# The experts' stage: chunks that cross the unit boundary, spare units that take half of a pair, and an inner loop for TensorE

### What is the reference?

```python
def moe_ffn(h, w_router, w_g, w_u, w_d):
    ...
    top_v, top_i = lax.top_k(logits, TOP_K)
    gates = jax.nn.softmax(top_v, axis=-1)
    flat_e = top_i.reshape(-1)
    order = jnp.argsort(flat_e)
    tok = order // TOP_K
    xs = hf[tok]
    sizes = jnp.bincount(flat_e, length=N_EXPERTS).astype(jnp.int32)
    g = lax.ragged_dot(xs, w_g, sizes)
    u = lax.ragged_dot(xs, w_u, sizes)
    y = lax.ragged_dot(jax.nn.silu(g) * u, w_d, sizes)
    y = y * gates.reshape(-1)[order][:, None].astype(y.dtype)
    return jnp.zeros_like(hf).at[tok].add(y).reshape(b, t, d)
```

### Which lines change?

- Chunk stream: the order of the chunks is changed so that the first two gate/up steps of the next unit belong to the stream of the unit before. Loads, ScalarE's and VectorE's splits of those chunks come among the last down products. The first unit's four are done ahead of the loop.
- Result: y is copied out at the end of its own unit, in one copy by ScalarE, where before each of two engines copied half in the unit after. The buffers lose their first unit.
- Spare units: the routing phase counts tiles, pairs and units for each expert, and as many pairs as there are spare units, from the first pair on, are made into two single units. VectorE has some 20 more small steps for this.
- TensorE's unit body: each step issues the first 7 of 8 contraction pieces of tile 0 ahead of the If on the second tile. Steps 0 to 3 are written out, steps 4 to 13 are an inner loop of five turns of two steps.

The core of the diff (VectorE's order, left out, mirrors ScalarE's):

```diff
-                step(nc.vector.tensor_reduce(nb[:, :], ind[:, :, :], AX.X, ALU.add))
+                step(nc.vector.tensor_reduce(tiles[:, :], ind[:, :, :], AX.X, ALU.add))
+                step(nc.vector.tensor_tensor(ind[:, :, :], bc(tiles[:, :], NE), c("pref2").unsqueeze(1).to_broadcast([P, NE, NE]), ALU.is_ge))
+                step(nc.vector.tensor_reduce(pairs[:, :], ind[:, :, :], AX.X, ALU.add))
+                step(nc.vector.tensor_tensor(units[:, :], tiles[:, :], pairs[:, :], ALU.subtract))
+                step(nc.vector.tensor_tensor_scan(end[:, :], c("ones")[:, 0:NE], pairs[:, :], 0.0, ALU.mult, ALU.add))
+                step(nc.vector.tensor_reduce(par[:, 0:1], units[:, :], AX.X, ALU.add))
+                step(nc.vector.tensor_scalar(par[:, 0:1], par[:, 0:1], -1.0, float(NUNIT), ALU.mult, ALU.add))
+                step(nc.vector.tensor_tensor(want[:, :], end[:, :], pairs[:, :], ALU.subtract))
+                step(nc.vector.tensor_tensor(want[:, :], par[:, 0:1].to_broadcast([P, NE]), want[:, :], ALU.subtract))
+                step(nc.vector.tensor_scalar(want[:, :], want[:, :], 0.0, None, ALU.max))
+                step(nc.vector.tensor_tensor(want[:, :], want[:, :], pairs[:, :], ALU.min))
+                step(nc.vector.tensor_tensor(nb[:, :], units[:, :], want[:, :], ALU.add))
+                step(nc.vector.tensor_tensor(pairs[:, :], pairs[:, :], want[:, :], ALU.subtract))
                 step(nc.vector.tensor_tensor_scan(end[:, :], c("ones")[:, 0:NE], nb[:, :], 0.0, ALU.mult, ALU.add))
                 step(nc.vector.tensor_tensor(start[:, :], end[:, :], nb[:, :], ALU.subtract))
+                step(nc.vector.tensor_scalar(par[:, :], pairs[:, :], float(UNIT), None, ALU.mult))
                 step(nc.vector.tensor_tensor(t[:, :, :], ps[:, 1, 0:NX * NE].rearrange("p (n e) -> p n e", e=NE),
-                                             start[:, :].unsqueeze(1).to_broadcast([P, NX, NE]), ALU.add))
+                                             par[:, :].unsqueeze(1).to_broadcast([P, NX, NE]), ALU.subtract))
+                step(nc.vector.tensor_scalar(over[:, :, :], t[:, :, :], float(P), None, ALU.is_ge))
...
+                step(nc.vector.tensor_scalar(want[:, :], start[:, :], float(UNIT), None, ALU.mult))
+                step(nc.vector.tensor_tensor(t[:, :, :], ps[:, 1, 0:NX * NE].rearrange("p (n e) -> p n e", e=NE),
+                                             want[:, :].unsqueeze(1).to_broadcast([P, NX, NE]), ALU.add))
+                step(nc.vector.scalar_tensor_tensor(out=t[:, :, :], in0=over[:, :, :], scalar=float(P), in1=t[:, :, :],
+                                                    op0=ALU.mult, op1=ALU.add))
...
-                nc.vector.tensor_scalar(R["slot"][:, :, :], slotf[:, :, :], float(UNIT), None, ALU.add).then_inc(slots, 1)
+                nc.vector.tensor_copy(R["slot"][:, :, :], slotf[:, :, :]).then_inc(slots, 1)
...
         def gu_chunk(q, j):
 
-            return 2 * q + j if q < 2 else 4 + 3 * (q - 2) + j
+            if q >= NP:
+                return FIRST + (NCH - 5, NCH - 3, NCH - 2, NCH - 1)[2 * (q - NP) + j]
+            return 2 * q + j if q < 2 else FIRST + 3 * (q - 2) + j
 
         def dn_chunk(q):
 
-            return 6 + 3 * q if q < NP - 2 else NCH - NP + q
+            return FIRST + (3 * q + 2 if q < NP - 2 else (NCH - 6, NCH - 4)[q - NP + 2])
...
+
+                def load(b, e, n, p, part):
+                    sp.wait_ge(split, b * NCH + (n + 1))
+                    w = packed[bass.ds(e, 1), p, :, part * 2048:(part + 1) * 2048].rearrange("a p n -> p (a n)")
+                    sp.dma_start(wst[:, slot(n), :], w).then_inc(wl[slot(n)], 16)
+
+                e0 = sp.value_load(R["expert"][0:1, 0:1], min_val=0, max_val=NE - 1)
+                for q in range(2):
+                    for j in range(2):
+                        load(0, e0, gu_chunk(q, j), q, j)
...
                     e = sp.value_load(R["expert"][0:1, bass.ds(b, 1)], min_val=0, max_val=NE - 1)
-                    for q in range(NP + 2):
-                        if q < NP:
-                            for j in range(2):
-                                load(gu_chunk(q, j), q, j)
-                        if q >= 2:
-                            load(dn_chunk(q - 2), q - 2, 2)
+                    for q in range(1, NP - 1):
+                        for j in range(2):
+                            load(b, e, gu_chunk(q + 1, j), q + 1, j)
+                        load(b, e, dn_chunk(q - 1), q - 1, 2)
+                    following = sp.value_load(R["expert"][0:1, bass.ds(b + 1, 1)], min_val=0, max_val=NE - 1)
+                    load(b, e, dn_chunk(NP - 2), NP - 2, 2)
+                    load(b, following, gu_chunk(NP, 0), 0, 0)
+                    load(b, e, dn_chunk(NP - 1), NP - 1, 2)
+                    load(b, following, gu_chunk(NP, 1), 0, 1)
+                    for j in range(2):
+                        load(b, following, gu_chunk(NP + 1, j), 1, j)
...
+                    pool.wait_ge(yev, b + 2)
                     pool.dma_start(ys_b[bass.ds(b, 1)].rearrange("a i p d -> p (a i) d"), y[:, :, :]).then_inc(yst, 16)
                     pool.wait_ge(yst, b * 16 + 16)
                     pool.sem_inc(yfree, 1)
-                pool.wait_ge(yev, 2 * NUNIT + 2)
-                pool.dma_start(ys_b[NUNIT].rearrange("i p d -> p i d"), y[:, :, :]).then_inc(yst, 16)
                 pool.wait_ge(rl, 16 * (NUNIT + 1))
-                pool.wait_ge(yst, 16 * (NUNIT + 1))
...
 
-                    def gate_up(q, tiles):
-                        pe.wait_ge(split, b * NCH + (RING + gu_chunk(q, 1) + 1))
-                        for i in range(tiles):
-                            if i == 1:
-                                pe.wait_ge(alr, b * NP + (q + 1))
-                            t = slice(i * P, (i + 1) * P)
-                            for k in range(KD):
-                                for j, (xx, w) in enumerate(((xh, guh), (xh, gul), (xl, guh))):
-                                    x = nc.tensor.matmul(ps[:, 2 * (q % 2) + i, :], xx[:, k, t], w[:, q % 2, k, :],
-                                                         start=(k == 0 and j == 0), stop=(k == KD - 1 and j == 2))
-                        x.then_inc(gud, 1)
-
-                    def turn_product(q, tiles):
-                        pe.wait_ge(prod, b * NP + (q + 2))
+                    def gate_up(q, i, k0, k1):
+                        t = slice(i * P, (i + 1) * P)
+                        for k in range(k0, k1):
+                            for j, (xx, w) in enumerate(((xh, guh), (xh, gul), (xl, guh))):
+                                x = nc.tensor.matmul(ps[:, 2 * (q % 2) + i, :], xx[:, k, t], w[:, q % 2, k, :],
+                                                     start=(k == 0 and j == 0), stop=(k == KD - 1 and j == 2))
+                        return x
+
+                    def turn_product(q, at, tiles):
+                        pe.wait_ge(prod, at + (q + 2))
                         for i in range(tiles):
                             for c in range(2):
                                 x = nc.tensor.transpose(ps[:, 2 * (q % 2) + 1, (2 * i + c) * P:(2 * i + c + 1) * P], a[:, q % 2, i, c, :], ident)
                         x.then_inc(tr, 1)
 
-                    def down(q, tiles):
-                        pe.wait_ge(alr, b * NP + (q + 3))
-                        pe.wait_ge(split, b * NCH + (RING + dn_chunk(q) + 1))
+                    def down(q, at, chunk, tiles):
+                        pe.wait_ge(alr, at + (q + 3))
+                        pe.wait_ge(split, chunk + (RING + dn_chunk(q) + 1))
                         if q == 0:
-                            pe.wait_ge(yev, b * 2 + 2)
+                            pe.wait_ge(yev, b + 1)
                         for i in range(tiles):
                             for c in range(2):
                                 for j, (aa, w) in enumerate(((ah, dnh), (ah, dnl), (al, dnh))):
@@ -1681,31 +1717,46 @@
                                                              start=(q == 0 and c == 0 and j == 0), stop=(q == NP - 1 and c == 1 and j == 2))
                         x.then_inc(dnd, 1)
 
-                    def step(q, tiles):
-                        if q < NP:
-                            gate_up(q, tiles)
+                    def step(q, at, chunk):
+                        pe.wait_ge(split, chunk + (RING + gu_chunk(q, 1) + 1))
+                        gate_up(q, 0, 0, KD - 1)
+                        with pe.If(second):
+                            gate_up(q, 0, KD - 1, KD)
+                            pe.wait_ge(alr, at + (q + 1))
+                            gate_up(q, 1, 0, KD).then_inc(gud, 1)
                             if q >= 1:
-                                turn_product(q - 1, tiles)
+                                turn_product(q - 1, at, 2)
                             if q >= 2:
-                                down(q - 2, tiles)
```

(172 more changed lines are left out.)

19 lines of the change are left out of this document (8 added, 11 removed).

### Where does the old version spend its time?

One profiled execution on the slowest core, in us unless ns is written; L12 is line 12 of the kernel. 1 busy time (PEld: TensorE's weight loads), 2 busy tenths in 40 slices (PEclk: granted clock), 3 DMA queues, 4 the chain that ended last, 5 costly groups with the idle time before them and its releaser, 6 DMA issues. The chain is left out here.

```text
span 6332.5 us, 61843 instructions
## 1 busy us (share of the span) xinstructions
PE 5437.7 (86%) x23504; PEld 4119.2 (65%) x23505; DVE 2779.3 (44%) x2871; ACT 2002.2 (32%) x1992; POOL 164.4 (3%) x240
## 2 busy tenths in 40 slices
PE   6899386699989889847659999999999999999994
PEld 3444265588877644435557877877777877877773
DVE  0220573311113322166247444465486454475586
ACT  1100221211113210021126334354475343364473
POOL 0000120000000000011010000000000000000000
PEclk8999697899999999968869999999999999999996
DMA  8111003221124411100378454576597455475695
GB/s 365 28 40 59 8 2 143 81 63 58 60 106 153 155 40 41 61 1 11 143 281 318 180 193 173 200 272 233 189 347 286 167 206 193 182 298 206 219 348 198
DMA packets 262806, 998.36 MB, mean 158 GB/s; under 512 B 39952, under 2 KB 112336, under 8 KB 176208
## 3 DMA queue, kind: packets, MB, share of 16 engines
q1 hardware_dynamic: 242880, 923.29, 39.9%
q0 software_dynamic: 13312, 50.34, 2.1%
q10 hardware_dynamic: 6288, 19.66, 0.8%
HBM read 907.49 MB, written 85.73 MB: 157 GB/s over the span
## 5 line engine op out<-in xcount | busy, mean ns | idle before, releaser
L1660 PE MATMUL ps<-moe_gate_up_hi,moe_xh 128*128 128x512 f32 x2576 | 1017.1, 395 | 97.4 <-DVE moe_gate_up_lo L1795 97.4
L1660 PE MATMUL ps<-moe_gate_up_lo,moe_xh 128*128 128x512 f32 x2576 | 1012.1, 393 | 0.2 <-issue 0.2
L1660 PE MATMUL ps<-moe_gate_up_hi,moe_xl 128*128 128x512 f32 x2576 | 1011.9, 393 | 0.0
L1795 DVE TENSOR_TENSOR moe_gate_up_lo<-moe_wst,moe_gate_up_hi 128x2048 fp32r<-128x2048 f32 x420 | 941.1, 2285 | 54.6 <-ACT moe_gate_up_hi L1731 54.6
L1731 ACT CAST moe_gate_up_hi<-moe_wst 128x2048 fp32r<-128x2048 f32 x420 | 781.2, 1919 | 0.2
L1660 PEld LDWEIGHTS ps<-moe_gate_up_hi,moe_xh 128*128 128x128 f32 x2576 | 489.9, 190 | 207.0 <-DVE moe_gate_up_lo L1795 105.3
L1660 PEld LDWEIGHTS ps<-moe_gate_up_lo,moe_xh 128*128 128x128 f32 x2576 | 490.4, 190 | 102.2 <-issue 0.6
L1660 PEld LDWEIGHTS ps<-moe_gate_up_hi,moe_xl 128*128 128x128 f32 x2576 | 489.5, 190 | 103.3
L1743 ACT ACTIVATE moe_sil<-ps 128x512 f32<-128x512 f32 x210 | 125.7, 598 | 1347.5 <-PE ps L1660 1347.5
L1801 DVE TENSOR_TENSOR moe_down_lo<-moe_wst,moe_down_hi 128x2048 fp32r<-128x2048 f32 x210 | 481.1, 2291 | 147.0 <-ACT moe_down_hi L1737 146.7
L1807 DVE TENSOR_TENSOR moe_a<-moe_sil,ps 128x512 f32<-128x512 f32 x210 | 143.7, 684 | 911.7 <-ACT moe_sil L1743 911.7
(11 more groups left out here) (317 smaller groups left out, 6507.9 us busy)
## 6 DMA issues: line engine op xcount, KB each, us to landing
moe_wst<-in_moe_packed SPq DMA_DIRECT2D x630, 1024.0 KB, 6.7
ada_w<-in_ada_packed SPq DMA_DIRECT2D x24, 2048.0 KB, 26.3
down_wst<-in_ffn_w_down SPq DMA_DIRECT2D x66, 512.0 KB, 3.5
xs_d<-route_zero SPq DMA_DIRECT2D x1, 17408.0 KB, 52.8
proj_w<-in_w_in SPq DMA_DIRECT2D x8, 2048.0 KB, 7.9
four_dft<-in_dft_seq SPq DMA_DIRECT2D x16, 1024.0 KB, 4.9
moe_rows<-xs_d POOLq DMA_DIRECT2D x16, 1024.0 KB, 6.5
ys_d<-moe_y POOLq DMA_DIRECT2D x16, 1024.0 KB, 8.9
```

Of the source, the lines that this page charges most:

```text
L1660: x = nc.tensor.matmul(ps[:, 2 * (q % 2) + i, :], xx[:, k, t], w[:, q % 2, k, :], start=(k == 0 and j == 0), stop=(k == KD - 1 and j == 2))
L1795: nc.vector.tensor_tensor(gul[:, q % 2, k, :], wst[:, slot(n), :].rearrange("p (k n) -> p k n", k=4), guh[:, q % 2, k, :].bitcast(F32), AL ...
```

### What were the times without the change?

| what | us |
|---|---|
| time, median of 3 (lowest to highest) | 6340.33 (6335.85 to 6340.67) |
| time of the profiled execution | 6334.62 |
| its span | 6332.5 |
| first start of the experts' token rows on TensorE | 3285.4 |
| last copy of y out of PSUM starts | 6234.3 |
| TensorE busy in the span | 5437.7 (86%) |
| VectorE busy in the span | 2779.3 (44%) |
| ScalarE busy in the span | 2002.2 (32%) |
| spare units, pairs and single units before | not in the trace by name; 15 units in all |

### What happened to the run time?

The kernel now needs 3.8% less time.

| kernel | median us | lowest to highest | ratio to before, 95% interval |
|---|---|---|---|
| before | 6340.44 | 6335.85 to 6340.67 | |
| changed | 6102.36 | 6098.27 to 6108.96 | 0.9623 (0.9612 to 0.9635) |

The change takes 238 us away. The profiled execution took 6100.45 us, with a span of 6098.5 us.

A forecast was written before the change was run, and what follows sets the result against it. The prediction took TensorE to bound the kernel inside a unit, with losses at boundaries. Its sum was 6340 - 233 - 105 + 5 = 6007 us; it predicted 6005 us, range 5945 to 6105 us.

The forecast's parts named there:

- What bounds the stage: Inside a unit TensorE is busy for the full 50 us, at 0.219 us an instruction; each boundary costs some 13 us.
- Number of spare units: At the last pair and two trailing single units: two units taken as spare, each turning a pair into a single, 233 us less.
- the case that was put aside: Fewer than two spare units, needing the experts' last tiles mostly empty: 768 padding rows or more, against some 512 on average.
- the mis-sized term: The saving from splitting pairs into single units: two spare units at 116.7 us each, 233 us less.
- Price of a tile: In TensorE's unit work, a tile's 532 instructions take 116.7 us at the steady rate of 0.219 us each.
- The boundary: Between units, with the next chunks already split, 13 us becomes 6 us, 15 x 7 = 105 us less.
- The inner loop: In TensorE's unit body, the early If and the inner loop free nothing that the rows show.
- the prediction's strongest way to slower: The inner loop's jump back starves TensorE: 5 us for each of 15 x 5 turns, 375 us, giving 6432 us; slower 0.05.
- Routing and the last copy: Routing's extra small steps and the longer last copy of y add about 5 us.

### Why the measured time came out as it did, and where the prediction failed

**The main cause.** Of the 238 us, 109 come from the spare unit. With the split of a pair taken back alone the kernel took 6211.8 us, against 6102.4. The other 125 to 129 us (before was 6336.8 us beside this run, 6340.4 us beside the changed kernel) come from the boundary between two units, where two waits ran side by side in the kernel before and hid each other. One was for weight chunks and products that VectorE split late. The other was for TensorE's own instructions, fetched anew after every jump back over its long unit body. Removing either alone gains little. The kernel before with the short body alone took 6307.7 us, 30 us less than before. The changed kernel with the long body took 6197.1 us. Adding back the split, 105 us by the periods of that kernel (242.5 us for a pair, 137.2 us for a single unit) or 109 us as above, gives 6302 to 6307 us, some 30 to 35 us less than before, for the new order alone; this last is an estimate, not run. Both together without the split took 6211.8 us: 125 us less than before, where the two parts sum to 60 to 65.

**What bounds the stage.** The prediction said that TensorE is full inside a unit and loses time at the boundary. The traces bear this out: 227 or 228 instructions in 50 us inside a unit before and after, and the mean pair fell from 246.9 to 237.8 us, the mean single unit from 136.7 to 128.3 us.

**Number of spare units.** The prediction took two, since with fewer the experts' last tiles would have to be mostly padding, and wrote 233 us. There was one: the matmuls of a kind fell from 2576 to 2464, from 23 tiles to 22. 22 tiles of 128 rows for 2,048 rows are 768 rows of padding, just the case that was put aside. Counting the reference's own choices on these inputs gives 8, 799, 257, 72, 167, 129, 305 and 311 rows for the eight experts: several end a few rows into a tile (8, 257, 129), and they need 14 units. The trace held the two trailing single units, not which of them was spare, and an average over routings says little about one routing. This is the mis-sized term: 109 us in place of 233.

**Price of a tile.** The prediction took 116.7 us, TensorE's steady rate. Measured were 109.4 us. In its place stands the difference of the two periods, 237.8 - 128.3 us: a pair now loses almost nothing at its boundary (against 237 us for 1080 instructions at 0.219 us), a single unit still some 8 us.

**The boundary.** The prediction had 13 us of each unit's boundary become 6, by splitting the next unit's first chunks ahead of its rows: 105 us. Measured were 125 us net of the later start, 131 with it, some 9 us for each of 15 units. The size is near, the reason was not. With only those two chunks put back behind the rows the kernel took 6111.2 us, 9 us more. Of the new order, another part did more. Before, TensorE waited 53.9 us in all for the low part of a unit's last down chunk, split behind two pieces of the next rows; with that chunk ahead of them the wait is gone, also where the two chunks are behind (9.7 us for the product's low part is left). How much of the order's gain belongs to this chunk, to the single copy of y, to the loads across the boundary, or to a load of ScalarE's function table (1.28 us ahead of each unit's first chunk before, gone after) was not taken apart.

**The inner loop.** This is the step that failed. The prediction said that the early If and the inner loop free nothing that the rows show. With the body written out again and the If ahead the kernel took 6197.1 us, 95 us more; with the inner loop kept and only the If put back, 6110.4 us. So the inner loop gives 87 us, and the prediction's strongest way to slower, that the inner loop's jump back would starve TensorE, had the sign wrong: the jump back of the loop over units, past the long body, had starved it. The prediction's price for it, 5 us a turn of the inner loop, stands in no row, and in the changed kernel no gate/up matmul waits for issue. The rows that the prediction read put TensorE's whole wait of 97.4 us down to VectorE's low part. In the kernel before the chunk did end last at most boundaries. But at four of 14 TensorE started 4.7 to 5.2 us after its chunks and rows were ready, 22 us in all with the smaller ones, and the profile named VectorE all the same; with the short body alone that delay is gone and the wait is 75.5 us. The instruction queue's row stood on the same page: 293 packets and 4.80 MB in the whole kernel before, 61 and 1.00 MB after, and none of these in the stage from its second unit on.

The Trainium skill, "Runtime: NRT & Kernel Launch", section "Instruction fetch mechanics", says that instructions come in blocks of 16 KiB and that TensorE's instruction memory holds 2048 instructions. The traces agree on the block: 3.62 MB in 221 packets are 16.4 KB each. By the program text the long body has 1628 matmuls and transposes and the short one 586, each with a weight load: an estimate of 3256 and 1172 instructions, one above and one below that page's 2048. No run here tried lengths between the two.

**Routing and the last copy.** The prediction allowed 5 us. The slots came 5.8 us later, and the copy of y takes 1.87 us where two engines took 1.00 and 1.22 side by side. TensorE took up the experts' rows 8.2 us later in this trace, and 4.8 us later in the one without the split, with the same routing steps.

The misses offset each other in part: 124 us too much for spare units, against 26 us too little at the boundary. The sum stood at 6007 us; the kernel took 6102 us, 3 us inside the range's upper end, which was drawn for one spare unit with most of the boundary gone. That it lies inside is in part luck. One spare unit with the prediction's own other terms gives 6340 - 117 - 105 + 5 = 6123 us, outside the range, and so is the 6197 us of the kernel without the inner loop, the part that the prediction put at nothing.

### What carries over to other kernels?

Where a loop closes over a long body, compare the traffic of the instruction queue inside the stage with none, and look for waits for "issue" behind the jump; if blocks come in on every turn, roll the body into an inner loop until none do. Where a profile names a releaser, check that it ended just before the wait did; here one had ended 5 us earlier. Before judging such a part, ask what else ends at the same time: two waits side by side each look worthless when removed alone, so test them from both ends, one added to the old kernel and one taken from the new. A gain that hangs on the data, such as a number of spare units, should be counted from the inputs or given as separate cases, not as an average.

### What did the runs show of the hardware?

- A jump back over a long body left TensorE idle for up to 9.5 us at the start of a unit with its data there; the waits put down to issue sum to 63.9 us over the stage of 15 units. What sets the length of one was not tested; the weight loads in flight are one candidate.
- A body of some 1,200 instructions (and one of some 1,400, with the If ahead) ran 15 times, with an inner loop of five turns each time. On the first pass five packets of 16.4 KB came in (six with the If ahead), on the other 14 none. In the section "Instruction fetch mechanics" of "Runtime: NRT & Kernel Launch" the Trainium skill says that a taken branch whose target lies outside a window of two pages forces a fetch; for the short body's 14 jumps back, over more than two such packets, the traces show none.
- In the kernel before, ScalarE loaded a function table at the head of each unit ahead of its first chunk (1.28 us, 15 times) and another ahead of Silu. In the changed kernel only the second is left.
- After a gap of 9.5 us TensorE's matmuls started 0.43 us apart instead of 0.22, the low one of its two clock levels, and the stretch of 50 us around it (3889 to 3939 us) shows a granted clock of 0.90.
